# Pooling branch: the halo projected from 32 tokens in plain float32 on column quarters of TensorE, and the output projection summed in three PSUM banks

## The edit

The halo part of each `pu` chunk (three fp32r matmuls over 128 tokens) goes. In its place GpSimd adds up the high and low part of the last 32 tokens (`h_halo`), SyncE loads the `pu` weights once more in float32 (`w_pu`, 8 chunks of 128 rows by 256 columns, 1 MB) and copies of the 32 norm factors (`r_halo`), and TensorE does eight float32 matmuls of 32 by 256. Chunk k writes the partitions of quarter k % 4, so that `u_halo` holds four partial sums, which the band matrix of the pooling adds. `w_pu` lies where `wg` was, so its load waits for the eighth shared tile. `pooled` moves from slot 9 to 12 and `pool_map` from 13 to 14. The second half of the output projection becomes two parts of 256 columns in banks of their own.

```diff
             sp.dma_start(pscale[:, :], d["pscale"]).then_inc(scale_in, 16)
+            sp.wait_ge(rstd_ready, 1)
+            for j in range(P // HB):
+                sp.dma_start(r_halo[HB * j:HB * (j + 1), :], rstd[P - HB:P, HALO:HALO + 1]).then_inc(halo_in, 16)
             load_to(own_at(13))
 
             sp.wait_ge(z_made, 4)
             sp.dma_start(band[:, :, :, :], d["band"]).then_inc(band_in, 16)
+            load_to(own_at(13) + 4)
+            sp.wait_ge(b_made, T)
+            sp.dma_start(w_pu[:, :, :], d["w_pu"]).then_inc(pu_in, 16)
             load_to(own_at(34))
...
-                if b == PG_:
-                    if k == 0:
-                        pe.wait_ge(z_kept, 3)
-                    last = three(bank[4][:, 0:PW], hT_hi[:, k, tiles(HALO)], hT_lo[:, k, tiles(HALO)],
-                                 hi[:, 0:PW], lo[:, 0:PW], k == 0, k == K - 1)
...
+            def halo():
+
+                pe.wait_ge(z_kept, 4)
+                pe.wait_ge(pu_in, 16)
+                pe.wait_ge(h_halo_ready, 1)
+                for k in range(K):
+                    rows = slice(HB * (k % 4), HB * (k % 4) + HB)
+                    last = mm(bank[4][rows, 0:PW], h_halo[:, k, :], w_pu[:, k, :], start=(k < 4), stop=(k >= 4))
+                last.then_inc(halo_made, 1)
+
             def pooled():
 
                 pe.wait_ge(band_in, 16)
                 pe.wait_ge(own_kept, PG_ + 1)
+                pe.wait_ge(halo_kept, 1)
...
-                if s == 9:
+                if s == 10:
+                    halo()
+                if s == 12:
                     pooled()
                 if s == 13:
-                    pool_map()
                     turn_queries()
                 if s == 14:
+                    pool_map()
                     logits(0, 0)
...
-            def out(first, end, half):
-                cols = slice(512 * half, 512 * half + 512)
+            def out(first, end, part):
+                cols = slice(*OUT_PARTS[part])
...
             out(0, 3, 1)
+            out(0, 3, 2)
             pe.wait_ge(mix_c, 1)
             turn_mix(5, 8, 1)
             out(3, 5, 1)
+            out(3, 5, 2)
             pe.wait_ge(mixT_kept, 2)
             out(5, 8, 0).then_inc(out_made, 1)
             out(5, 8, 1).then_inc(out_made, 1)
+            out(5, 8, 2).then_inc(out_made, 1)
...
-                    run(pg_tok[:, :], bank[3][:, 0:PW + GKW], ACT.Copy, scale=r_own)
-                    run(u_halo[:, :], bank[4][:, 0:PW], ACT.Copy, scale=rstd[:, HALO:HALO + 1]).then_inc(own_kept, 1)
+                    run(pg_tok[:, :], bank[3][:, 0:PW + GKW], ACT.Copy, scale=r_own).then_inc(own_kept, 1)
...
+                if s == 11:
+                    act.wait_ge(halo_made, 1)
+                    act.wait_ge(halo_in, 16 * (P // HB))
+                    run(u_halo[:, :], bank[4][:, 0:PW], ACT.Copy, scale=r_halo[:, :]).then_inc(halo_kept, 1)
...
-            for first, end in OUT_PARTS:
-                n = first // 512
-                dve.wait_ge(out_made, n + 1)
-                vec.tensor_tensor(outb[:, first:end], bank[2 + n][:, first - 512 * n:end - 512 * n], x_own[:, first:end],
+            for part, (first, end) in enumerate(OUT_PARTS):
+                dve.wait_ge(out_made, part + 1)
+                vec.tensor_tensor(outb[:, first:end], bank[2 + part][:, 0:end - first], x_own[:, first:end],
                                   ALU.add).then_inc(out_added, 1)
...
                 if s == 9:
+                    pool.wait_ge(b_made, T)
+                    late = slice(OWN * P - HB, OWN * P)
+                    gp.tensor_tensor(h_halo[:, :, :], hT_hi[:, :, late].bitcast(F32), hT_lo[:, :, late].bitcast(F32), ALU.add).then_inc(
+                        h_halo_ready, 1)
...
-            for n, back in enumerate((0, P)):
-                dist = i - j + back
+            for n, token in enumerate((j, j % HB - HB)):
+                dist = i - token
```

More of the change, by code:

```diff
@@ L36 @@
 GB = 32
+HB = 32
 TAU = 16.0
@@ L122, in program @@
         rstd2 = sb("rstd2", [P, T])
+        r_halo = sb("r_halo", [P, 1])
         iw = sb("iw", [P, IH])
@@ L189, in program @@
         place([("w_aq", [P, K, AW], F32, W0 + 12288), ("hT_own", [P, K, P], F32, W0 + 24576)])
-        place([("gate", [P, D], F32, W1),
+        place([("gate", [P, D], F32, W1), ("w_pu", [P, K, PW], F32, W1 + 4096), ("h_halo", [P, K, HB], F32, W1 + 12288),
                ("ed", [P, T - 1, GKW], F32, ATOK),
@@ L217, in program @@
         v_ = placed
-        (w_aq, hT_own, hT_hi, hT_lo, wa_hi, wa_lo, wg_hi, wg_lo, wv_hi, wv_lo, raw, w_iq, wiq_hi, wiq_lo, ikT, iqT, relus_late,
+        (w_pu, h_halo, w_aq, hT_own, hT_hi, hT_lo, wa_hi, wa_lo, wg_hi, wg_lo, wv_hi, wv_lo, raw, w_iq, wiq_hi, wiq_lo, ikT, iqT, relus_late,
          a_tok, x_raw, x_sq, sq_sum, nl, gk, v_tok, kT, q_tok, qT, nlp, pscale, scores, relus, ggT,
@@ L223, in program @@
             v_[n] for n in (
-                "w_aq hT_own hT_hi hT_lo wa_hi wa_lo wg_hi wg_lo wv_hi wv_lo raw w_iq wiq_hi wiq_lo ikT iqT relus_late a_tok "
+                "w_pu h_halo w_aq hT_own hT_hi hT_lo wa_hi wa_lo wg_hi wg_lo wv_hi wv_lo raw w_iq wiq_hi wiq_lo ikT iqT relus_late a_tok "
                 "x_raw x_sq sq_sum nl gk v_tok kT q_tok qT nlp pscale scores relus ggT iq_tok ksq ksq_late sp_r "
@@ L243, in program @@
         bank = [ps[:, i, :] for i in range(8)]
-        first_in, const_in, band_in, wpd_in, scale_in = (sem(n) for n in ("first_in", "const_in", "band_in", "wpd_in", "scale_in"))
+        first_in, const_in, band_in, wpd_in, scale_in, halo_in, pu_in = (
+            sem(n) for n in ("first_in", "const_in", "band_in", "wpd_in", "scale_in", "halo_in", "pu_in"))
+        h_halo_ready, halo_made, halo_kept = sem("h_halo_ready"), sem("halo_made"), sem("halo_kept")
         xT_in = [sem(f"xT_in{i}") for i in range(8)]
@@ L818, in out @@
                     turned = mix[:, tiles(k)] if k < PAIRS else mixT[:, k, :]
-                    last = mm(bank[2 + half], turned, wo[:, k, cols], start=(k == 0), stop=(k == K - 1))
+                    last = mm(bank[2 + part][:, 0:cols.stop - cols.start], turned, wo[:, k, cols], start=(k == 0), stop=(k == K - 1))
                 return last
@@ L987, in _ @@
                     keep_suffix(2 * s - 23)
-                if s == 10:
+                if s == 11:
+                    act.wait_ge(halo_made, 1)
+                    act.wait_ge(halo_in, 16 * (P // HB))
+                    run(u_halo[:, :], bank[4][:, 0:PW], ACT.Copy, scale=r_halo[:, :]).then_inc(halo_kept, 1)
+                if s == 13:
                     act.wait_ge(pooledT_made, 1)
@@ L1471 @@
         "w_a": chunks(ik, gg, iw, ak), "w_g": chunks(gk, av0), "w_v": chunks(av1), "w_iq": chunks(iq), "w_gv": chunks(gv),
-        "w_own0": chunks(aq), "w_own1": chunks(pu, gq),
+        "w_pu": chunks(pu), "w_own0": chunks(aq), "w_own1": chunks(pu, gq),
         "const": const, "qgain": rows(att_q_gain, HD), "kgain": rows(att_k_gain, HD),
```

## The computation

```python
h = rms_norm(x, norm_g)
(aq, ak, av, az, iq, ik, iw, pu, pz, gq, gk, gv, gg, gz) = split_columns(h @ w_in)
ya = sparse_attention(q, k, v, iq, ik, iw) * silu(az)      # top-256 keys by an indexer
yb = pool_mixer(pu, pool_w, pool_scale) * silu(pz)         # trailing means over 2, 4, 8, 16 tokens
yc = rms_norm(gla_chunked(gq, gk, gv, glog)) * silu(gz)    # gated linear attention
return x + concatenate([ya, yb, yc]) @ w_out
```

## The kernel as it stood

| what | value |
|---|---|
| time, median of 3 | 220.02 us |
| profiled execution, its own time | 219.73 us |
| its span, slowest core | 218.0 us (cores 217.2 to 218.0) |
| TensorE busy | 209.3 us, 96% |
| VectorE busy | 150.6 us, 69% |
| GpSimd busy | 118.6 us, 54% |
| ScalarE busy | 103.7 us, 48% |
| granted TensorE clock | 0.998 to 1.000 of full speed |
| data moved | 31.28 MB, mean 143 GB/s |

### One profiled run, no edit

How to read it: one execution, slowest core, us unless ns; L and a number is a source line. 1 busy time by engine, 2 the same in 40 slices (tenths; PEclk the granted TensorE clock), 3 DMA queues, 4 the chain that set the end, 5 groups by cost and what they waited for, 6 DMA issues and landing times.

```text
span 218.0 us, 3771 instructions; the slowest of 8 cores (217.2 to 218.0 us)
## 1 busy us (share of the span) xinstructions
PE 209.3 (96%) x1393; PEld 178.5 (82%) x1393; DVE 150.6 (69%) x308; ACT 103.7 (48%) x196; POOL 118.6 (54%) x121
## 2 busy tenths in 40 slices
PE   7989999999999999899999999999999999999994
PEld 5878888978687989799988899898878879987541
DVE  2299999657789999999999999994237372222102
ACT  5494484343545498553638437666082505220100
POOL 0289929578808299999989648796901000000200
PEclk9999999999999999999999999999999999999999
DMA  5899797304682315341343434236799999130002
GB/s 135 204 334 276 205 293 203 81 9 102 140 260 73 80 45 145 88 128 51 99 130 114 144 103 125 63 101 120 241 171 254 327 293 350 57 93 6 0 0 96
DMA packets 16434, 31.28 MB, mean 143 GB/s; under 512 B 2336, under 2 KB 8608, under 8 KB 16160
## 3 DMA queue, kind: packets, MB, share of 16 engines
q1 hardware_dynamic: 16272, 31.04, 50.4%
q10 hardware_dynamic: 144, 0.00, 0.0%
HBM read 30.51 MB, written 0.52 MB: 142 GB/s over the span
## 4 chain that ended last, share of the span: by engine, by line
PE 53%; DVE 17%; POOL 16%; issue 6%; DMA 3%; ACT 2%; SPq 1%; DVEq 0%; ACTq 0%; POOLq 0%
PE ps L410 8%; PE ps L745 8%; DVE sq_sum L1098 7%; PE ps L412 7%; PE ps L411 7%; POOL own_lo L1335 7%; PE ps L819 6%; POOL rk L1361 4%; DMA x_raw<-in_xT 3%; PE ps L640 3%; PE ps L726 3%; PE ps L710 2%; DVE relus L1150 2%; POOL nl L1366 2%; POOL nl L1375 2%
## 5 line engine op out<-in xcount | busy, mean ns | idle before, releaser
L1335 POOL TENSOR_TENSOR own_lo<-raw,own_hi 128x512 fp32r<-128x512 f32 (+2 forms) x32 | 43.2, 1366 | 10.5 <-ACT own_hi L901 10.0
L1150 DVE TENSOR_SCALAR_CACHE_REDUCE relus<-scores,cand 128x1024 uint8<-128x1024 f32 x32 | 40.6, 1269 | 0.0
L901 ACT ACTIVATE own_hi<-raw 128x512 fp32r<-128x512 f32 (+2 forms) x32 | 18.7, 592 | 17.5 <-DMA raw<-in_w_own 8.9
L410 PE MATMUL ps<-wa_hi,hT_hi 128*128 128x468 f32 x64 | 24.7, 387 | 1.0 <-DVE hT_lo L1091 0.6
L411 PE MATMUL ps<-wa_lo,hT_hi 128*128 128x468 f32 x64 | 24.3, 380 | 0.0
L412 PE MATMUL ps<-wa_hi,hT_lo 128*128 128x468 f32 x64 | 24.1, 376 | 0.0
L1434 POOL TENSOR_SCALAR gtmp<-gss 128x4 f32<-128x4 f32 x1 | 0.2, 193 | 40.2 <-ACT osq L1065 40.2
L410 PE MATMUL ps<-wg_hi,hT_hi 128*128 128x288 f32 x64 | 20.6, 322 | 0.3
L410 PE MATMUL ps<-wv_hi,hT_hi 128*128 128x288 f32 x64 | 18.9, 296 | 0.5 <-PE ps L412 0.3
L411 PE MATMUL ps<-wg_lo,hT_hi 128*128 128x288 f32 x64 | 18.9, 295 | 0.0
L411 PE MATMUL ps<-wv_lo,hT_hi 128*128 128x288 f32 x64 | 18.9, 295 | 0.0
(11 more groups left out here) (232 smaller groups left out, 523.1 us busy)
## 6 DMA issues: line engine op xcount, KB each, us to landing
raw<-in_w_own SPq DMA_DIRECT2D x16, 256.0 KB, 2.8
wo<-in_w_out SPq DMA_DIRECT2D x8, 512.0 KB, 8.6
x_raw<-in_xT SPq DMA_DIRECT2D x14, 256.0 KB, 5.6
xu_first<-in_x SPq DMA_DIRECT2D x8, 256.0 KB, 6.7
raw<-in_w_a SPq DMA_DIRECT2D x8, 234.0 KB, 5.0
raw<-in_w_own SPq DMA_DIRECT2D x8, 224.0 KB, 2.9
w_aq<-in_w_own SPq DMA_DIRECT2D x2, 768.0 KB, 8.2
raw<-in_w_gv SPq DMA_DIRECT2D x8, 192.0 KB, 2.5
```

Of the source, the lines that this page charges most:

```text
L410: mm(out, a_hi, b_hi, start=start, stop=False, **more)
L901: run(own_hi[m % RING][:, 0:own_width(m)], raw[:, i % RAW, 0:own_width(m)], ACT.Copy).then_inc(own_rounded, 1)
L1150: link(vec.tensor_scalar(out=seen[:, 0:S], in0=scores[:, :], scalar1=threshold, scalar2=None, op0=op, op1=ALU.add, accum_out=cnt[:, :]))
L1335: gp.tensor_tensor(own_lo[m % RING][:, 0:width], raw[:, own_at(m) % RAW, 0:width], own_hi[m % RING][:, 0:width].bitcast(F32), ALU.subtract ...
```

## Timing with the edit

Slower: a run takes 12.8% more time than it did.

The changed kernel takes 248.22 us (median of 4 runs, 247.78 to 248.69) against 220.0 us, a ratio of 1.128 (95% interval 1.125 to 1.132). The change makes the kernel slower by 28 us.

What follows compares the result with a forecast made beforehand. GpSimd was taken to bound slots 4 to 8 up to 111 us, TensorE alone afterwards. Loss 5.1 at chunk 19 + 1.1 new halo - 0.4 at the end = 5.8 us, less 0.3 slack: 225.5 us, range 222.8 to 227.8.

Steps and rivals of the forecast that it cites:

- The direction and its reason: Whole kernel: slower, chance 0.88, as chunk 17's raw load stands behind the eighth tile's wait and 1 MB of w_pu.
- The gain of the removed matmuls: Slots 4 to 8, before 101.6 us: 24 halo matmuls, 2.9 us in all, gain nothing since GpSimd sets the pace.
- How long the load takes: Raw load of chunk 17 behind w_pu: 2.8 us plus 3.1 for 1 MB, expected 6 to 6.5, landing near 108.2.
- What TensorE does meanwhile: After the eighth tile: chunk 17 ready at 110.1 us, GpSimd's work then gives chunk 19 at 116.3 against 111.2, 5.1 lost.
- The new halo and the end: Slot 10: new halo matmuls cost about 1.1 us; at the end one of two adds, 0.4 us, runs under the matmuls.
- slack: Later in the kernel, after the stall: 0.3 us taken off the predicted loss of 5.8 us.
- The way to end faster: Load served beside w_pu, or GpSimd catches up: halo gain survives, 2.2 us gained, 217.8 us; chance of faster 0.09.

## Review

### Why the prediction was right in its direction and far off in its size

The measured 28 us have two causes. The first, 10 to 11 us, is an order of loads: a megabyte of weights and a wait for the eighth shared tile put in front of the raw loads in SyncE's fixed order stopped TensorE for 9.0 us (7.1 to 9.0 us over the cores) and left it at half clock behind the stop. Those three lines alone, added to the kernel before, took it from 221.2 to 232.8 us on one chip and from 220.0 to 232.5 on another; on that other chip the whole change took 231.1 us. The second, 17 us, is TensorE's granted clock, which fell to 0.81 between 94 and 96 us on some pairs of cores and stayed there: cores at full clock before and after the stop ended at 227 to 228 us, the others at 245 to 247. Leaving out the old halo matmuls, with the order of loads as it was, took the kernel from 220.2 to 236.7 us on one chip, with the same fall at the same place, and changed nothing on another (221.1 against 221.2 us).

- **The direction and its reason.** The prediction said that the raw load of chunk 17 would come late behind the wait and the megabyte, and that this costs more than the rest gains. That was right.
- **The gain of the removed matmuls is swallowed.** Right. The prediction read from GpSimd's unbroken row of splits that TensorE keeps pace with it. With the matmuls left out and the order of loads as it was, the ratio was 1.000 (0.999 to 1.001), and the wait for `own_lo` in slot 5 grew from 0.5 to 0.9 us over the cores to 1.6 us. In the changed kernel the eighth tile did end 1.2 us earlier on core 0 (102.12 against 103.28 us), and the stop that follows it begins that much earlier.
- **How long the load takes.** Predicted 6 to 6.5 us, worked out from one 256 KB load and the fastest slice; measured on core 0 from 102.15 to 109.90 us, 7.7 us; the raw loads there took 5.6 to 7.6 us over the cores (medians of four). The megabyte itself took 4.6 to 6.9 us, not the 3.1 us worked out from the fastest slice. A small miss.
- **What TensorE does meanwhile.** This step failed. The prediction let TensorE go on for 3.8 us after the tile (103.63 to 107.44 us on core 4 of the trace before), until it needs chunk 17, and then counted GpSimd's work up to chunk 19: 5.1 us lost at chunk 19. Measured on core 0 were 9.4 us there (120.26 against 110.88 us), the half clock of the next point included. The step left out that ScalarE does its work in order: its rounding of chunk 17 stands ahead of the copy of the keys, which TensorE needs first. TensorE stopped at once, for 9.0 us; the transposes of the keys moved from 103.28 to 111.12 us on core 0, 7.8 us. With the copy put ahead of the rounding the stop came in front of chunk 17 and was 4.1 to 7.1 us. GpSimd's work up to chunk 19 did not decide: its split ended at 117.74 us, and TensorE reached chunk 19 at 120.26 us without a wait.
- **The clock behind a stop.** Not in the prediction. The granted clock was 0.50 (1.2 GHz) when TensorE began again, and the work from the transposes to the end of chunk 16 took 4.2 us (111.12 to 115.31) where it had taken 2.2 (103.28 to 105.51): 2.0 us more. The next transposes of keys are 9.8 us late (119.91 against 110.07 us), which is 7.8 + 2.0.
- **The new halo and the end.** Predicted 1.1 us and 0.4 us. The eight matmuls in quarters took 1.0 us (134.55 to 135.55), and one add of 0.42 us instead of two (0.76 us) is left behind the last matmul, 0.34 us. Both right; the latter was too small to tell by the clock (ratio 0.998, 0.996 to 1.001).
- **The sum, without the second cause.** 7.8 + 2.0 + 1.0 - 0.3 = 10.5 us; core 0, which never fell to 0.81, took 227.9 us against 217.8, 10.1 more. The 0.3 us that the prediction took off for slack has no row behind it. With the prediction's own terms but the right standstill and half clock it would have said about 230.5 us, and 231.1 was measured where no clock stayed low. That is above the predicted range, 222.8 to 227.8 us, even without the second cause.
- **The way to end faster.** The prediction's rival was that the load of chunk 17 is served beside the megabyte and the kernel ends 2.2 us faster. With the megabyte issued by ScalarE, so that no load stood behind it, the kernel took 225.0 us against 221.2: the loads beside it were slowed, and TensorE stopped for 0.6 to 3.4 us at the next copy of keys.
- **The lasting 0.81.** Not in the prediction, and 17 of the 28 us. The trace of the kernel before gave no sign of it: 1.00 throughout, on all cores. The Trainium skill names such a state: "TensorE: Matmul & The Clock Gate", Part 1, tells of a peak-current limit that takes a whole die to 13/16 of the clock (81.2%) once three of its cores run dense matmuls, and holds it while they last. The 0.81 and its lasting agree with the traces. That it takes the whole die does not always: here pairs fell (cores 4 and 5 but not 6 and 7 with the matmuls left out). The kernel before, with TensorE 96% busy, had no lasting fall in 31 of its 33 executions on the three chips of the experiments; in the other two all four cores of one die had it, at mean clocks of 0.81 to 0.86.

By these runs the fall depends on the chip, or on its state at the time, as well: with the old halo matmuls left out it came in 5 of 6 executions on one chip and in none of 10 on another, and the whole change on a third had none in 4. The kernel before had it in 1 of 7, 1 of 19 and 0 of 7. What about the missing matmuls brings it is not settled. TensorE is idle longer in front of chunk 11 (busy 0.5 us of 2 instead of 1.1, between 88 and 90 us) and then works without a break, with a different mix of matmuls, until the fall. That is where the traces differ, not a shown cause: core 0 of the changed kernel had the same pause (0.5 us busy of the same 2) and never fell, and so had cores 0, 2 and 6 of the kernel with the matmuls left out (0.4 us). No run tried an equal pause with the matmuls kept.

### What to carry to other kernels

Where one queue issues all loads in a fixed order, a load put into it delays everything behind it, by its wait and by its bytes; look up the first load behind it, and then every engine that works in order and waits for that load, since what stops the critical engine may be an unrelated copy queued behind that wait. A standstill of TensorE cost its length and the half clock behind it, here 7.8 and 2.0 us. Work taken off an engine that waits for another one anyway gained nothing here, and on one chip the granted clock fell with it in 5 of 6 executions: compare clocks core by core before any row is read.

### What the runs showed of the hardware

- A megabyte issued by ScalarE slowed the loads that SyncE issued beside it about as much as when it stood in front of them: 7.0 us instead of 2.8 for 256 KB on core 7, while w_pu took 5.5. The Trainium skill says so in "DMA: Bandwidth & Descriptors", Issuing engines are not separate DMA queues: all of them run on the same 16 DMA engines and interleave. The trace agrees with it.
- After a standstill of 9.0 us the granted clock was 0.50 and came back to 1.00 about 4 us after the work began again; 1.5 us of standstill on a core left it at 1.00. After 2.8 us on another, which ended at 113.1 us, it was 0.66 from 115 to 120 us.
- The 0.81 level came by pairs of cores (0 and 1, 2 and 3, 4 and 5, 6 and 7), one to three of them in an execution, and cost 16.6 us where it started at 95 us (234.8 against 218.2 us).
- Eight float32 matmuls of 256 columns on quarters of the array took 1.0 us together.
